# Convolution of a Conformer layer on one Trainium2 chip: squares summed chunk by chunk on TensorE, and the second phase's silus behind the last block

## The chip, the cores and the metric

The kernel runs on the 8 cores of one Trainium2 chip, each with its own sequence of the prompt batch and its own 16 sequences of the sample batch; the cores exchange nothing. The time is that of the slowest core, in microseconds of the device. A core has TensorE (PE, matmuls), VectorE (DVE), ScalarE (ACT), GpSimd (POOL) and SyncE (SP, which only starts DMAs here). Each engine works through a queue of its own in order; semaphores order the queues against each other.

## What is computed

One inference step of a decoder trunk of 4 layers, 1024 wide. Layers 0 and 2 mix by pooling and spatial gating; layers 1 and 3 are Conformer convolutions; each layer is followed by a squared-ReLU MLP. A core has 2048 prompt tokens and 64 sample tokens. The change touches layers 1 and 3:

```python
def conformer_conv_layer(x, hist, g_norm, w_pw1, w_dw, b_dw, ln_g, ln_b, w_pw2):
    h = rmsnorm(x, g_norm)
    z = h @ w_pw1                                   # (B, L, 2*1024)
    glu = z[..., :D_CONV] * jax.nn.sigmoid(z[..., D_CONV:])
    c, new_hist = causal_dwconv(glu, hist, w_dw, b_dw)   # width 31, per channel
    c = jax.nn.silu(layernorm(c, ln_g, ln_b))       # mean and variance over the 1024 channels
    return x + c @ w_pw2, new_hist
```

The layer norm needs, for each token, the mean and the mean square over all 1024 channels, which lie on 8 chunks of 128 partitions.

## The kernel before

Channels lie on partitions, tokens on the free axis. The 2048 prompt tokens are split in four phases r = 0 to 3 of 512 tokens (every fourth token group). `convolve(n)` for n = 0 to 31 handles block n: phase r = n // 8, chunk c = n % 8 of 128 channels. It runs as 36 or 32 matmuls of 32 columns, four side by side (L860), against small diagonal matrices that VectorE builds ahead (`build`, L1418, three buffers, so build(n) waits for the end of block n - 3) from weights that GpSimd loads (`load_wP`). The result lies in one of four PSUM banks.

For each block ScalarE evicts the bank twice: with the bias into `cout(r)` (L1118), and squared into `sqs[n % 4]`, bf16 (L1122, signal `convsq`). For each odd m = n VectorE's `pair(m)` adds the squares of blocks m - 1 and m in place (L1454) and then adds the two convolutions, one from PSUM and one from `cout`, into `msum` (L1456, signal `paired`). TensorE's `sums(m)`, three blocks later in its queue, multiplies both by a matrix of 1/1024, so that four pairs add up to the mean (L872) and the mean square (L874) of a phase. ScalarE then squares the mean (`mean_square`, L1087), VectorE forms the variance (L1462), ScalarE takes ln and exp for the inverse root (`roots`, L1098 and L1102). `cout(r)` is centred on VectorE, two chunks at a time (`minus_mean`, L1467), and multiplied by the root: chunks 0, 1, 4, 5 by VectorE (`times_root`, L1474, signal `cnorm`), the others by GpSimd (`pool_times`, L579, signal `ptimes`). ScalarE's `silu(r, c)` (L1111, signal `silued`) makes the bf16 operand `sil[r % 2]`.

This norm work of phase r - 1 is laid into the blocks of phase r by hand, in the loops over n of `act_c` and `dve_c`. Silus 0 and 1 of phase r - 1 stand behind block c = 7 of phase r, the other six behind c = 0, 1, 2 of phase r + 1; so those of phase 1 are done within phases 2 and 3. Behind the last block TensorE runs `group(r, o)`: the output projection of phase r, 8 groups of 8 matmuls for each phase (L896), with the last two `sums` inside the first groups. VectorE adds each group into X (L1211) and finishes the norm of phase 3 between these additions; then come the sample tokens and the MLP, whose first weights (`load_w1`, L444) take the ring page that held `cout(1)` and so wait for the silus of phase 1. GpSimd's queue carries these loads, the `load_wP` and the `pool_times` in one order.

Of the kernel before, what the change touches and what calls it, by code (L numbers as in the profile page):

```python
# [9 lines left out]
ALU = mybir.AluOpType  # L10
# [83 lines left out]
def write_program(tables):  # L94
# [188 lines left out]
    def ps_sq(r):  # L283
        return 5 + 2 * (r % 2)
# [297 lines left out]
    def pool_c(l):  # L582
        i = l // 2
        POOL.wait_ge(*rooted.at(("c", l, 2)))
        for c in (6, 7):
            if c == 7:
                POOL.wait_ge(*pnormed.at(("c", l, 2, 6)))
            POOL.e.tensor_tensor(out=ptmp, in0=X[:, c, 1024:1536], in1=n_rt[:], op=ALU.mult
                                 ).then_inc(*pnormed.up(("c", l, 2, c, "root")))
            POOL.wait_ge(*pnormed.at(("c", l, 2, c, "root")))  # L590
            POOL.e.tensor_scalar(out=at(2)[:, c, :], in0=ptmp, scalar1=pc(PC_NMIX + 8 * l + c), scalar2=None,
                                 op0=ALU.mult).then_inc(*pnormed.up(("c", l, 2, c)))
        POOL.wait_ge(*hid.at((l - 1, 3, 3, 7)))
        load_wP(l, 0)
        POOL.wait_ge(*cacc.at((l, NB - 1)))
        load_wP(l, 1)
        POOL.wait_ge(*csamp.at((l, "in")))
        POOL.wait_ge(*cvcopy.at((l, "s")))
        POOL.wait_ge(*d_gl.at((l, "p")))
        POOL.e.dma_start(out=pw2, in_=w_pw2_d[i].rearrange("(kc p) n -> p kc n", p=128)).then_inc(*d_pw2.up(l, 16))  # L600
        for r in range(4):
            for p in range(4):
                if r and p == 2:
                    pool_times(l, r - 1, 1)
                if r and p == 3:
                    pool_times(l, r - 1, 3)
                if r and p == 0 and r < 3:
                    POOL.wait_ge(*built.at((l, 8 * r - 1)))
                    load_wP(l, r + 1)
                if r == 3 and p == 1:  # L610
                    POOL.wait_ge(*silued.at((l, 1, 7)))
                    load_w1(l, 0)
        POOL.wait_ge(*conv.at((l, NB - 1)))
        load_w2(l, 0)
        pool_times(l, 3, 1)
        pool_times(l, 3, 3)
        load_w1(l, 1)
        POOL.wait_ge(*silued.at((l, 3, 7)))
        load_w2(l, 1)
# [186 lines left out]
    def pe_c(l):  # L806
# [58 lines left out]
        def sums(m):  # L865

            r, p = m // 8, m % 8 // 2
            if p == 0:
                pe_take(("lm", l, r), centred, (l, r, 3), ps_mean(r))
                pe_take(("lq", l, r), cstat, (l, r), ps_sq(r))  # L870
            PE.wait_ge(*paired.at((l, m)))
            PE.e.matmul(psum[:, ps_mean(r), :], lhsT=mean_b[:], rhs=msum[p % 2], start=(p == 0), stop=(p == 3),  # L872
                        skip_group_check=True)
            PE.e.matmul(psum[:, ps_sq(r), :], lhsT=mean_b[:], rhs=sqs[(m - 1) % 4], start=(p == 0), stop=(p == 3),  # L874
                        skip_group_check=True).then_inc(*lsum.up((l, m)))

        for n in range(32):
# [193 lines left out]
    def act_c(l):  # L1071
        i = l // 2
        ACT.wait_ge(*sacc.at((l, "s")))
        ACT.e.activation(out=sgs[0], in_=psum[:, banks.of["s", l, "s"], :], func=AF.Sigmoid).then_inc(*sigm.up((l, "s")))
        for blk in range(NB):
            ACT.wait_ge(*sacc.at((l, blk)))
            if blk:
                ACT.wait_ge(*glu.at((l, "new", blk - 2) if blk > 1 else (l, "s")))
            ACT.e.activation(out=sgs[(blk + 1) % 2], in_=psum[:, banks.of["s", l, blk], :], func=AF.Sigmoid  # L1079
                             ).then_inc(*sigm.up((l, blk)))  # L1080

        def mean_square(r):
            ACT.wait_ge(*lsum.at((l, 8 * r + 7)))
            if r:
                ACT.wait_ge(*cnorm.at((l, r - 1, 2)))
                ACT.wait_ge(*ptimes.at((l, r - 1, 3)))
            ACT.e.activation(out=n_rt[:], in_=psum[:, ps_mean(r), :], func=AF.Square).then_inc(*meansq.up((l, r)))  # L1087

        def mean_square_s():
            ACT.wait_ge(*lsum.at((l, "s")))  # L1090
            ACT.e.activation(out=rs_s, in_=psum[:, banks.of["ls", l], 0:NS], func=AF.Square).then_inc(*meansq.up((l, "s")))

        def roots(keys):

            for key in keys:
                ap = n_rt[:] if key != "s" else rs_s
                ACT.wait_ge(*cstat.at((l, key) if key != "s" else (l, "s", "var")))
                ACT.e.activation(out=ap, in_=ap, func=AF.Ln, bias=eps_t[:, 0:1]).then_inc(*clog.up((l, key)))  # L1098
            for key in keys:
                ap = n_rt[:] if key != "s" else rs_s  # L1100
                ACT.wait_ge(*clog.at((l, key)))
                ACT.e.activation(out=ap, in_=ap, func=AF.Exp, scale=-0.5).then_inc(*croot.up((l, key)))  # L1102

        def silu(r, c):
            if c // 2 % 2 == 0:
                ACT.wait_ge(*cnorm.at((l, r, c // 2)))
            else:
                ACT.wait_ge(*ptimes.at((l, r, c // 2)))
            if r > 1:
                ACT.wait_ge(*csum.at(("p", l, r - 2, 7)))  # L1110
            ACT.e.activation(out=sil[r % 2][:, c, :], in_=cout(r)[:, c, :], func=AF.Silu,  # L1111
                             scale=pc(PC_CLG + 8 * i + c), bias=pc(PC_CLB + 8 * i + c)).then_inc(*silued.up((l, r, c)))

        for n in range(32):
            r, c = n // 8, n % 8
            ACT.wait_ge(*conv.at((l, n)))
            ps = psum[:, banks.of["cv", l, n], :]
            ACT.e.activation(out=cout(r)[:, c, :], in_=ps, func=AF.Identity, bias=pc(PC_BDW + 8 * i + c)  # L1118
                             ).then_inc(*convw.up((l, n)))
            if n >= 4:  # L1120
                ACT.wait_ge(*lsum.at((l, (n - 4) | 1)))
            ACT.e.activation(out=sqs[n % 4], in_=ps, func=AF.Square, bias=pc(PC_BDW + 8 * i + c)  # L1122
                             ).then_inc(*convsq.up((l, n)))
            if n == 0:
                ACT.wait_ge(*csamp.at((l, "in")))
                ACT.e.activation(out=sqb_s, in_=Ds, func=AF.Square).then_inc(*convsq.up((l, "s")))
            if r > 1 and c < 3:
                silu(r - 2, 2 * c + 2)
                silu(r - 2, 2 * c + 3)
            if r and c == 3:  # L1130
                if r == 1:
                    mean_square_s()
                mean_square(r - 1)
            if r and c == 4:
                roots((0, "s") if r == 1 else (r - 1,))
            if r and c == 7 and r < 3:
                silu(r - 1, 0)
                silu(r - 1, 1)
        mean_square(3)
        roots((3,))  # L1140
        for c in range(8):
            ACT.wait_ge(*cnorm.at((l, "s")))
            ACT.e.activation(out=at(4)[:, c, :], in_=Ds[:, c, :], func=AF.Silu,
                             scale=pc(PC_CLG + 8 * i + c), bias=pc(PC_CLB + 8 * i + c)).then_inc(*silued.up((l, "s", c)))
        for c in range(8):
            silu(2, c)
        ACT.wait_ge(*silued.at((l, 2, 7)))
        act_squares(("f", l, 0), 0)
        act_squares(("f", l, 0), 1)
        for c in range(8):  # L1150
            silu(3, c)
        act_root(("f", l, 0))
        act_squares(("f", l, 1), 0)
        act_squares(("f", l, 1), 1)
        act_root(("f", l, 1))
# [243 lines left out]
    def dve_c(l):  # L1399
# [23 lines left out]
        for blk in range(NB):  # L1423
            c, j = blk // 4, blk % 4
# [23 lines left out]
        def pair(m):  # L1448
# [2 lines left out]
            DVE.wait_ge(*convsq.at((l, m)))  # L1451
            if m >= 5:
                DVE.wait_ge(*lsum.at((l, m - 4)))
            DVE.e.tensor_tensor(out=sqs[(m - 1) % 4], in0=sqs[(m - 1) % 4], in1=sqs[m % 4], op=ALU.add  # L1454
                                ).then_inc(*paired.up((l, m, "squares")))
            DVE.e.scalar_tensor_tensor(out=msum[c // 2 % 2], in0=psum[:, banks.of["cv", l, m], :],  # L1456
                                       scalar=pc(PC_BDW + 8 * i + c), in1=cout(r)[:, c - 1, :], op0=ALU.add, op1=ALU.add
                                       ).then_inc(*paired.up((l, m)))
# [53 lines left out]
        times_root(2, 2)  # L1512
        for o in range(8):
            add(0, o)
            if o == 2:
                variance(3)
            if 3 <= o < 7:
                minus_mean(3, o - 3)
            if o == 5:
                times_root(3, 0)  # L1520
            if o == 7:
                times_root(3, 2)
        for o in range(7):
            add(1, o)
        dve_add_chunks(("f", l, 0))
        add(1, 7)
        for o in range(8):
# [121 lines left out]
```

## Time and profile before

| | |
|---|---|
| Time, median of 3 runs (lowest to highest) | 2775.97 us (2774.93 to 2776.18) |
| Profiled execution: its time | 2798.42 us |
| Profiled execution: span of the slowest core (of all cores) | 2797.4 us (2769.4 to 2797.4) |
| TensorE busy in the span | 2671.8 us, 96% |
| VectorE busy | 1550.2 us, 55% |
| ScalarE busy | 827.8 us, 30% |
| GpSimd busy | 229.6 us, 8% |
| Chain that ended last, by engine | PE 88%, DVE 5%, issue 2%, ACT 2%, DMA 1% |

The profile is of one execution, on its slowest core, core 4. In a list in order of time each row has the start and the length of one instruction, or of several of a kind that follow each other, and in brackets how long its engine stood idle before it and which instruction ended that. Lengths overlap a little with the next row's start, since an instruction is still emptying its pipe when the next begins; matmul lengths most of all. So the cost of one in a row is read from start to start, or from a row with many.

### The profile page before, as it was taken

How to read it: one execution, taken by the hardware profiler on the slowest of the kernel's cores; microseconds unless marked ns; L12 is line 12 of the kernel's file. 1: busy time of each engine (PE TensorE's matmuls, PEld its weight loads, DVE VectorE, ACT ScalarE, POOL GpSimd, SP SyncE). 2: the span in 40 equal slices, each digit the busy share in tenths (PEclk: the TensorE clock that was granted, in tenths of full speed). 3: DMA queues.
4: the chain of work that ended last, by engine and by line, in shares of the span. 5: the costliest groups of instructions: out<-in, count | busy, mean ns of one | idle time of the engine just before them, and what ended most of it. 6: DMA issues, size and time to landing. Idle time of an engine off the chain costs nothing.

```text
span 2797.4 us, 48686 instructions; the slowest of 8 cores (2769.4 to 2797.4 us)
## 1 busy us (share of the span) xinstructions
PE 2671.8 (96%) x19281; PEld 1263.0 (45%) x19281; DVE 1550.2 (55%) x2392; ACT 827.8 (30%) x1210; POOL 229.6 (8%) x217
## 2 busy tenths in 40 slices
PE   4999999999997999999999999999999899999997
PEld 1444444444553444444444444444455344444443
DVE  3666543447668764433567754433665786444346
ACT  3433112123237521121244321121321753111123
POOL 2211000001002100000022200000010120000000
PEclk8789999999999999999999999999999999999998
DMA  9207213040022604123040534123100280214003
GB/s 197 49 12 123 30 32 51 11 78 3 8 43 37 103 1 61 25 37 48 1 61 1 84 51 61 20 41 61 18 10 3 47 121 1 31 30 61 1 16 110
DMA packets 100990, 124.27 MB, mean 44 GB/s; under 512 B 25920, under 2 KB 65472, under 8 KB 100416
## 3 DMA queue, kind: packets, MB, share of 16 engines
q0 software_dynamic: 69008, 95.50, 23.0%
q1 hardware_dynamic: 31760, 25.66, 3.6%
q8 instruction: 158, 2.59, 0.4%
q14 instruction: 64, 0.52, 0.1%
HBM read 206.62 MB, written 14.15 MB: 79 GB/s over the span
## 4 chain that ended last, share of the span: by engine, by line
PE 88%; DVE 5%; issue 2%; ACT 2%; DMA 1%; DVEq 0%; ACTq 0%; SPq 0%; POOLq 0%
PE psum L653 73%; PE psum L825 8%; PE psum L896 4%; PE psum L860 3%; DVE A L1197 1%; DVE A L1186 1%; DMA X<-xT 1%; DMA ring<-ab_w_in 0%; ACT work L970 0%; DVE X L1197 0%; ACT A L1122 0%; PE psum L641 0%; ACT work L1111 0%; DVE A L1456 0%; ACT A L1118 0%
## 5 line engine op out<-in xcount | busy, mean ns | idle before, releaser
L653 PE MATMUL psum<-A,ring 128*128 128x512 bf16 (+1 forms) x6656 | 1196.0, 341 | 8.8 <-DVE A L1323 6.1
L653 PE MATMUL psum<-work,ring 128*128 128x512 bf16 (+1 forms) x5120 | 927.3, 342 | 0.0
L653 PEld LDWEIGHTS psum<-A,ring 128*128 128x128 bf16 x6656 | 552.9, 99 | 631.3 <-issue 84.6
L970 ACT ACTIVATE work<-psum 128x512 f32<-128x512 f32 x528 | 315.1, 597 | 1386.6 <-PE psum L653 1374.6
L1211 DVE TENSOR_TENSOR X<-psum,X 128x512 f32<-128x512 f32 x660 | 451.3, 689 | 406.7 <-PE psum L653 388.8
L1241 DVE TENSOR_TENSOR work<-psum,work 128x512 bf16<-128x512 f32 x528 | 362.5, 691 | 550.1 <-ACT work L970 549.8
L653 PEld LDWEIGHTS psum<-work,ring 128*128 128x128 bf16 x5120 | 431.8, 98 | 482.8
L825 PE MATMUL psum<-A,ring 128*32 128x512 bf16 x4096 | 223.2, 381 | 3.1 <-DVE A L1197 3.1
L1197 DVE SCALAR_TENSOR_TENSOR A<-X,pcols_sb,n_rt 128x512 bf16<-128x512 f32 x252 | 189.7, 775 | 15.3 <-ACT n_rt L955 15.3
L825 PEld LDWEIGHTS psum<-A,ring 128*32 128x32 bf16 x4096 | 119.8, 97 | 105.9 <-issue 5.5
L935 ACT ACTIVATE A<-X 128x2048 bf16<-128x2048 f32 (+1 forms) x77 | 132.9, 1753 | 69.7 <-DVE X L1211 38.0
L444 POOL DMA_DIRECT2D ring<-ffn_w x48 | 42.7, 893 | 1048.6 <-PE psum L653 984.3
L860 PE MATMUL psum<-ring,work 128*32 128x507 bf16 (+8 forms) x2176 | 126.2, 386 | 0.0
L896 PE MATMUL psum<-work 128*128 128x512 bf16 x512 | 112.5, 379 | 0.2
L1186 DVE TENSOR_TENSOR A<-A 128x2048 bf16<-128x2048 bf16 (+1 forms) x129 | 88.5, 687 | 36.4 <-ACT A L935 27.1
L1079 ACT ACTIVATE work<-psum 128x512 f32<-128x512 f32 x64 | 38.0, 598 | 181.5 <-PE psum L825 181.5
L653 PE MATMUL psum<-ring,A 128*128 128x512 bf16 (+1 forms) x272 | 71.1, 426 | 19.1 <-DVE A L1197 13.1
L1432 DVE TENSOR_TENSOR ring<-psum,work 128x512 bf16<-128x512 f32 x64 | 44.2, 691 | 77.6 <-PE psum L825 73.9
L860 PEld LDWEIGHTS psum<-ring,work 128*32 128x32 bf16 x2176 | 57.1, 98 | 66.1 <-issue 16.8
L896 PEld LDWEIGHTS psum<-work 128*128 128x128 bf16 x512 | 49.8, 98 | 61.5 <-issue 2.0
L556 POOL TENSOR_TENSOR work<-work 128x526 f32<-128x526 f32 (+7 forms) x70 | 72.5, 1036 | 18.7 <-ACT work L1052 10.6
L1370 DVE TENSOR_SCALAR work<-work 128x512 bf16<-128x512 f32 (+1 forms) x34 | 36.2, 1120 | 44.7 <-ACT work L1062 44.7
(126 smaller groups left out, 1050.6 us busy)
## 6 DMA issues: line engine op xcount, KB each, us to landing
ring<-ffn_w POOLq DMA_DIRECT2D x32, 1024.0 KB, 16.7
ring<-ffn_w POOLq DMA_DIRECT2D x16, 2048.0 KB, 16.6
ring<-c_w_pw POOLq DMA_DIRECT2D x4, 2048.0 KB, 17.3
yT<-X SPq DMA_DIRECT2D x8, 1024.0 KB, 4.2
ring<-ab_w_in POOLq DMA_DIRECT2D x6, 1024.0 KB, 14.3
X<-xT SPq DMA_DIRECT2D x3, 2048.0 KB, 24.3
ring<-ab_w_out POOLq DMA_DIRECT2D x2, 2048.0 KB, 33.4
work<-c_w_pw POOLq DMA_DIRECT2D x2, 2048.0 KB, 17.7
```

What stands on the lines that cost most here:

```text
L556: POOL.e.tensor_tensor(out=sl(dst, lo, L), in0=sl(cur, lo, L), in1=sl(cur, lo - sh, L - sh), op=ALU.add).then_inc(*summed.up((l, T, g, ste ...
L653: ins = PE.e.matmul(out, lhsT=lhs(k), rhs=rhs(k), start=(k == 0), stop=(k == 7), skip_group_check=True)
L825: ins = PE.e.matmul(parts(psum[32 * q:32 * q + 32, b, :]), lhsT=w[:, k, 32 * blk:32 * blk + 32], rhs=phase(q, k), start=(k == 0), stop=(k ...
L860: ins = PE.e.matmul(psum[32 * j:32 * j + 32, b, d:512], lhsT=dg[:, 9 * j + d, :], rhs=gluP[:, 4 * c + j, 0:512 - d], start=(d == 0), stop= ...
L896: ins = PE.e.matmul(psum[:, b, :], lhsT=pw2[:, k, o * 128:(o + 1) * 128], rhs=sil[r % 2][:, k, :], start=(k == 0), stop=(k == 7), skip_gro ...
L935: ACT.e.activation(out=norm_sq(key, lo, hi), in_=xphase(key[2], lo, hi) if phased(key) else X[:, lo:hi, t.x0:t.x0 + t.n], func=AF.Square). ...
L970: ACT.e.activation(out=rbs[n % 2], in_=psum[:, banks.of["h", l, q, ti, j], :], func=AF.Relu).then_inc(*relued.up((l, q, ti, j)))
L1186: DVE.e.tensor_tensor(out=norm_sq(key, 0, w), in0=norm_sq(key, 0, w), in1=norm_sq(key, w, 2 * w), op=ALU.add).then_inc(*added.up(key + (w, ...
L1197: DVE.e.scalar_tensor_tensor(out=out, in0=x, scalar=pc(norm_gain(key) + c), in1=r, op0=ALU.mult, op1=ALU.mult).then_inc(*normed.up(key + ( ...
L1211: DVE.e.tensor_tensor(out=x, in0=ps, in1=x, op=ALU.add).then_inc(*xnew.up(key))
L1241: DVE.e.tensor_tensor(out=hb[:, j, :] if ti < 4 else hb[:, :, :NS], in0=psum[:, banks.of["h", l, q, ti, j], :] if ti < 4 else smp(psum[:, ...
L1432: DVE.e.tensor_tensor(out=gluP[:, blk, :], in0=ps, in1=sg, op=ALU.mult).then_inc(*glu.up((l, blk)))
```

## The change

1. `pair` no longer adds the squares. `sums` issues two matmuls for them, one for each block of the pair, into the same bank, with a wait of its own for `convsq`: three matmuls of 128x512 instead of two.
2. ScalarE's silus of phase 1 leave the loop over the blocks (two behind block 23, six in phase 3) and stand, all eight, behind the last block and ahead of the mean square of phase 3. Those of phase 0 stay where they were.
3. GpSimd's `load_w1(l, 0)`, which waits for the last of these silus, moves from the multiplies of phase 3's loop to behind the wait for the last block and `load_w2(l, 0)`.
4. On VectorE the variance of phase 3 stands behind addition 4 of the first group instead of 2, the centring behind 5 to 7 and addition 0 of the second group, and the two multiplies by the root behind its additions 1 and 2.

```diff
--- before.py
+++ after.py
@@ -607,11 +607,10 @@
                 if r and p == 0 and r < 3:
                     POOL.wait_ge(*built.at((l, 8 * r - 1)))
                     load_wP(l, r + 1)
-                if r == 3 and p == 1:
-                    POOL.wait_ge(*silued.at((l, 1, 7)))
-                    load_w1(l, 0)
         POOL.wait_ge(*conv.at((l, NB - 1)))
         load_w2(l, 0)
+        POOL.wait_ge(*silued.at((l, 1, 7)))
+        load_w1(l, 0)
         pool_times(l, 3, 1)
         pool_times(l, 3, 3)
         load_w1(l, 1)
@@ -871,7 +870,10 @@
             PE.wait_ge(*paired.at((l, m)))
             PE.e.matmul(psum[:, ps_mean(r), :], lhsT=mean_b[:], rhs=msum[p % 2], start=(p == 0), stop=(p == 3),
                         skip_group_check=True)
-            PE.e.matmul(psum[:, ps_sq(r), :], lhsT=mean_b[:], rhs=sqs[(m - 1) % 4], start=(p == 0), stop=(p == 3),
+            PE.wait_ge(*convsq.at((l, m)))
+            PE.e.matmul(psum[:, ps_sq(r), :], lhsT=mean_b[:], rhs=sqs[(m - 1) % 4], start=(p == 0), stop=False,
+                        skip_group_check=True)
+            PE.e.matmul(psum[:, ps_sq(r), :], lhsT=mean_b[:], rhs=sqs[m % 4], start=False, stop=(p == 3),
                         skip_group_check=True).then_inc(*lsum.up((l, m)))
 
         for n in range(32):
@@ -1124,18 +1126,20 @@
             if n == 0:
                 ACT.wait_ge(*csamp.at((l, "in")))
                 ACT.e.activation(out=sqb_s, in_=Ds, func=AF.Square).then_inc(*convsq.up((l, "s")))
-            if r > 1 and c < 3:
-                silu(r - 2, 2 * c + 2)
-                silu(r - 2, 2 * c + 3)
+            if r == 2 and c < 3:
+                silu(0, 2 * c + 2)
+                silu(0, 2 * c + 3)
             if r and c == 3:
                 if r == 1:
                     mean_square_s()
                 mean_square(r - 1)
             if r and c == 4:
                 roots((0, "s") if r == 1 else (r - 1,))
-            if r and c == 7 and r < 3:
-                silu(r - 1, 0)
-                silu(r - 1, 1)
+            if r == 1 and c == 7:
+                silu(0, 0)
+                silu(0, 1)
+        for c in range(8):
+            silu(1, c)
         mean_square(3)
         roots((3,))
         for c in range(8):
@@ -1451,8 +1455,6 @@
             DVE.wait_ge(*convsq.at((l, m)))
             if m >= 5:
                 DVE.wait_ge(*lsum.at((l, m - 4)))
-            DVE.e.tensor_tensor(out=sqs[(m - 1) % 4], in0=sqs[(m - 1) % 4], in1=sqs[m % 4], op=ALU.add
-                                ).then_inc(*paired.up((l, m, "squares")))
             DVE.e.scalar_tensor_tensor(out=msum[c // 2 % 2], in0=psum[:, banks.of["cv", l, m], :],
                                        scalar=pc(PC_BDW + 8 * i + c), in1=cout(r)[:, c - 1, :], op0=ALU.add, op1=ALU.add
                                        ).then_inc(*paired.up((l, m)))
@@ -1512,16 +1514,16 @@
         times_root(2, 2)
         for o in range(8):
             add(0, o)
-            if o == 2:
+            if o == 4:
                 variance(3)
-            if 3 <= o < 7:
-                minus_mean(3, o - 3)
-            if o == 5:
-                times_root(3, 0)
-            if o == 7:
-                times_root(3, 2)
+            if o > 4:
+                minus_mean(3, o - 5)
         for o in range(7):
             add(1, o)
+            if o == 0:
+                minus_mean(3, 3)
+            if o in (1, 2):
+                times_root(3, 2 * o - 2)
         dve_add_chunks(("f", l, 0))
         add(1, 7)
         for o in range(8):
```

## Rows read from the trace of the kernel before

**Rows 1.** The page, part 4: the chain that ended last, shares of the span by engine

```profile
PE 88%; DVE 5%; issue 2%; ACT 2%; DMA 1%; DVEq 0%; ACTq 0%; SPq 0%; POOLq 0%
```

**Rows 2.** TensorE in order of time, layer 1: start, length, instruction [idle before, who ended it]

```profile
853.40 0.38 PE L872 MATMUL psum<-A,mean_b 128*128 128x512 bf16 x1 [1.22 <-DVE A L1456]
...
853.92 3.78 PE L860 MATMUL psum<-ring,work 128*32 128x512 bf16 x64
860.74 0.38 PE L872 MATMUL psum<-A,mean_b 128*128 128x512 bf16 x1 [3.04 <-DVE A L1456]
...
861.26 3.62 PE L860 MATMUL psum<-ring,work 128*32 128x512 bf16 x64
...
870.14 0.38 PE L872 MATMUL psum<-A,mean_b 128*128 128x512 bf16 x1 [1.17 <-DVE A L1456]
...
878.01 0.38 PE L872 MATMUL psum<-A,mean_b 128*128 128x512 bf16 x1 [3.74 <-DVE A L1456]
...
884.76 0.38 PE L872 MATMUL psum<-A,mean_b 128*128 128x512 bf16 x1 [2.61 <-DVE A L1456]
...
894.16 0.38 PE L872 MATMUL psum<-A,mean_b 128*128 128x512 bf16 x1 [1.17 <-DVE A L1456]
...
900.70 0.38 PE L872 MATMUL psum<-A,mean_b 128*128 128x512 bf16 x1 [2.28 <-DVE A L1456]
...
903.96 0.38 PE L872 MATMUL psum<-A,mean_b 128*128 128x512 bf16 x1 [0.94 <-DVE A L1456]
...
904.38 28.07 PE L896 MATMUL psum<-work 128*128 128x512 bf16 x128
```

**Rows 3.** Line L872 in both layers: what its idle waited for, us and times

```profile
  DVE A L1456: 29.1, 15
  DVE A L1494: 1.5, 2
```

**Rows 4.** TensorE in order of time, layer 3

```profile
2217.11 5.30 PE L860 MATMUL psum<-ring,work 128*32 128x512 bf16 x64
```

**Rows 5.** VectorE in order of time, layer 1

```profile
849.31 2.95 DVE L1418 TENSOR_TENSOR work<-diag_sb,work 128x1152 bf16<-128x1152 bf16 x1
852.18 0.41 DVE L1454 TENSOR_TENSOR A<-A 128x512 bf16<-128x512 bf16 x1
...
857.37 2.56 DVE L1454 TENSOR_TENSOR A<-A 128x512 bf16<-128x512 bf16 x1
...
860.52 1.21 DVE L1474 TENSOR_TENSOR ring<-ring,n_rt 128x1024 f32<-128x1024 f32 x1
...
903.73 2.70 DVE L1474 TENSOR_TENSOR A<-A,n_rt 128x1024 f32<-128x1024 f32 x1
```

**Rows 6.** GpSimd in order of time, layer 1

```profile
856.92 2.73 POOL L579 TENSOR_TENSOR ring<-ring,n_rt 128x1024 f32<-128x1024 f32 x1 [5.29 <-DVE ring L1467]
...
890.48 1.84 POOL L444 DMA_DIRECT2D ring<-ffn_w  x2 [6.81 <-ACT work L1111]
...
902.95 2.40 POOL L579 TENSOR_TENSOR A<-A,n_rt 128x1024 f32<-128x1024 f32 x1 [3.34 <-DVE A L1467]
```

**Rows 7.** ScalarE in order of time, layer 1

```profile
861.82 1.52 ACT L1111 ACTIVATE work<-ring,pcols_sb 128x512 bf16<-128x512 f32 x2 [3.44 <-DVE ring L1474]
...
885.84 1.52 ACT L1111 ACTIVATE work<-ring,pcols_sb 128x512 bf16<-128x512 f32 x2 [3.90 <-DVE ring L1474]
...
906.58 0.60 ACT L1087 ACTIVATE n_rt<-psum 128x512 f32<-128x512 f32 x1 [7.64 <-DVE A L1474]
...
910.38 1.28 ACT L1143 ACT_TABLE_LOAD   x1
...
915.01 5.75 ACT L1111 ACTIVATE work<-A,pcols_sb 128x512 bf16<-128x512 f32 x8 [0.57 <-PE psum L896]
```

**Rows 8.** DMA issues from 800 to 1000 us: KB each, median us from issue to landing

```profile
ring<-ffn_w POOLq DMA_DIRECT2D x4, 1024.0 KB, 14.9
```

**Rows 9.** Engines in a stretch of layer 3: busy (instructions), PEclk, DMA share, GB/s

```profile
2200.00:2226.00 26.00, 21.74 (x336) 9.22 (x332) 23.18 (x28) 21.83 (x34) 6.51 (x3) 0.93 0.09 14
```


## The prediction

> **What bounds the kernel now.** I read the chain that ended last first: TensorE holds 88% of it [rows 1], so time comes back only where TensorE stands still, and every matmul added costs its length. Then I went through TensorE in order of time in the touched stretch, the convolution of layer 1 [rows 2]; the reader should look for the brackets ahead of mean matmuls (L872). There are eight ended by VectorE's L1456, the pair sum whose semaphore the mean matmul waits for: 1.22, 3.04, 1.17, 3.74, 2.61, 1.17, 2.28 and 0.94, together 16.2 us. A ninth, ended by L1494, is half of 1.5 us in two layers [rows 3]. That makes **16.9 us** of idle time in layer 1. Over both layers the same two causes have 29.1 and 1.5 [rows 3], so layer 3 stands idle for 13.7; there two blocks ran slowly (one in rows 4: 5.30 us where 3.62 is usual in rows 2) and filled the other 3.3. One walk serves for both layers.
>
> **Why VectorE is late.** The removed addition of squares (L1454) takes 0.41 us at 852.18 and 2.56 at 857.37 [rows 5]. Laid beside GpSimd's rows, the long one ends at 859.93, just behind GpSimd's multiply (856.92 to 859.65) [rows 6]. L1474 shows the same: 1.21 at 860.52, 2.70 at 903.73 [rows 5], where it ended 1.08 behind GpSimd's end of 905.35 [rows 6]. So does the build of a diagonal (L1418): 2.95 at 849.31, 2.4 times the 1.21 of L1474 for as many elements [rows 5]. All three read two operands from SBUF. The Trainium skill (SBUF — State Buffer, the part on the shared port pair) calls it an exclusive lock between GpSimd and a VectorE instruction with two SBUF inputs, where the loser "fully blocks". By that rule, what now stands behind GpSimd's start inherits the block, and the sum is as below; the row at 903.73 agrees. If L1474 were not blocked, the two new idle times below (0.7 and 0.65) would fall away.
>
> **The change, part by part.**
>
> 1. Added: one matmul of 128x512 for each `sums`, 16 in a layer. 128 in a row took 28.07 us, 0.219 each [rows 2]: **3.5 us** a layer. Its own wait (`convsq`) is over before `paired` can be, since the pair sum waits for it too. From 853.40 to 853.92 two mean matmuls took 0.52 [rows 2]; if a wait between two cost all that is above 0.21, the new one costs 0.31, 5.0 in all. I take 3.5, as it stands between two of its kind.
>
> 2. Removed: 16 additions a layer, about 0.33 us each where nothing blocks (0.41 less the 0.08 by which neighbours overlap), and the block where GpSimd holds. What it gives must be walked. Times are those of the rows; four matmuls ahead of the ninth idle time cost 0.9 with no gain, are in the 3.5, and shift all engines alike.
>  - *1.22 (853.40)*: VectorE is two additions (0.67) earlier, TensorE two matmuls (0.44) later. Left 0.1; TensorE's clock time is 0.45 ahead behind it.
>  - *3.04 (860.74)*: the pair sum stood behind the blocked addition. Now it stands in its place, at 857.37 less two additions: 856.7 instead of 859.9. TensorE started 0.88 behind it, so now at 857.6; it arrives at 857.70 (860.74 less 3.04) less 0.45, 857.25. Left 0.35.
>  - The multiply (L1474 at 860.52) follows at 857.4 and is blocked until GpSimd ends, now 859.0, plus 1.08: 860.1 instead of 861.7. The build behind it ends 0.65 later; TensorE has then done the block between and wants it at 860.1. **New idle 0.7** ahead of L860.
>  - *1.17 (870.14)*: here ScalarE leads. Its silu of 861.82 had waited 3.44 us for that multiply [rows 7]; it starts 1.65 earlier, and with it the mean square, variance and pair sum. TensorE is early too: the mean matmul comes 2.0 us sooner with 1.15 left.
>  - *3.74 (878.01)*: in front of this pair sum a build is blocked, as at 849.31, not the addition. VectorE is 2.3 us ahead, no more. Left 3.2.
>  - *2.61 (884.76)*: like the 3.04, but VectorE is 4.8 us earlier and TensorE has two blocks to run. Left 0. The multiply behind is blocked and the build late: **new idle 0.65**.
>  - *1.17, 2.28, 0.94*: see 3. Left 0.
>
>  Left in all: 0.75 + 0.1 + 0.35 + 0.7 + 1.15 + 3.2 + 0.65 = 6.9. So 16.9 - 6.9 = **10.0 us** come back.
>
> 3. Moved: the eight silus of the second phase. Where they stood, ScalarE waited 3.90 us (885.84) for the blocked multiply before it could evict the next blocks [rows 7]. Without them each block is evicted as it ends, the variance is ready when VectorE asks, and the 1.17 goes; the 2.28 and 0.94 stood behind one more blocked addition. Behind the last block ScalarE was idle for 7.64 us (906.58); eight silus take 5.75 (915.01) and a table 1.28 (910.38), 7.0 in all [rows 7]. The second group of output matmuls needs them, which starts 8 x 8 x 0.219 = 14 us behind the last block, and they are ready at about 8. Cost nothing; with that cover gone, up to 7 us a layer.
>
> 4. On VectorE the variance of the fourth phase goes from behind the third addition to behind the fifth, the last centring and both roots into the second group. The silus that need them wait for that group's last matmul anyway; an estimate with the multiplies at 1.21 and 2.70 [rows 5] puts the last root 5 us ahead of it. Nothing.
>
> 5. On GpSimd the load of w1 (890.48, two issues in 1.84 us [rows 6]) goes behind the last block, the w2 load and the silus, some 10 us later, and stands ahead of two multiplies whose roots are not ready by then. A half lands 14.9 us after issue [rows 8]. TensorE first reads it four groups (55 us) behind the last block; with a w2 load ahead of it in the queues it has landed by 45. Nothing.
>
> **The sum.** 10.0 - 3.5 = 6.5 us a layer, two layers: **13 us**. What follows is TensorE's own work, so it stays won. The profiled execution took 2798.42 us (2797.4 of span and 1.0 around it); less 13 it would be 2785.4. It is 22.45 above the median of the runs, 2775.97, and the stall times in it are semaphore times, not a share of the span, so the same 13 comes off the median: **2763.0 us**.
>
> **Rivals.**
>  - *The clock falls where nothing hides it* (0.15). In layer 3 the 64 matmuls of 2217.11 took 5.30 us, 1.7 more than 3.62 [rows 2, 4], behind a long idle; the granted clock over that stretch is 0.93 [rows 9], so part of it ran at 1.2 GHz. It cost nothing, as TensorE then waited less. With a 3.2 kept and the idle behind it gone, 1.7 is exposed once or twice a layer, 3.4 to 6.7 us in all: 2766 to 2770. The Trainium skill (TensorE: Matmul & The Clock Gate, Part 1) says that the default state is throttled and activity releases it; the trace agrees in that the slow block stands behind an idle.
>  - *The block only moves* (0.07, slower). GpSimd's 2.7 us fall on the multiply and the next build, and TensorE waits for `built` what it no longer waits for `paired`. The added matmuls stand as loss: 2 x 3.5 = 7, 2783. It decides once less than 3.5 of the 16.9 us come back. Against it: a build is asked for at least one block (1.8 us) later than a pair sum.
>  - *About even* (0.11). A third to a half of the 10.0 returns, 3.5 to 5 us a layer, since ScalarE's chain of the third phase is as late as before. 2770 to 2776.
>  - *More* (0.07). The 3.2 and the 1.15 shrink too, up to 4.4 a layer: 2754.
>
> **How the numbers follow.** The forecast (0.60) is 2763, 2757 to 2767 with its own terms (a matmul at 0.22 or 0.31; four left idle times off by 0.7 each). The range, 2755 to 2771, takes in the clock case; the even, the slower and the deepest case are left out, 0.2. A difference under 0.2% (5.6 us) can't be told from no change here. Faster by more: 0.60 + 0.07 + 0.14 of the clock case = 0.81. Within: 0.12. Slower: 0.07.
>
> **What would show it.** Three matmuls in each `sums` and no L1454. Idle ahead of the second phase's mean matmul of 0.4 instead of 3.04; one near 3.2 left in the third phase; none in the fourth. L1474 at 2.7 us or so twice a layer. Eight silus in a row behind the last block, and no idle of TensorE in the groups. The 50.6 us from 853.40 to 903.96 become about 43.5. Wrong if idle of over 1 us appears at L860, if the second group or the first hidden matmul waits, or if the mean matmuls still wait 3 us in the second phase.

## The result, and the profile after

The changed kernel takes **2764.25 us** in its profiled execution and in the median of its runs (lowest 2762.81), against 2775.97 before. The ratio is **0.9958** (95% interval 0.9944 to 0.9972): 11.7 us faster, 7.8 to 15.5 by the interval. Forecast were 2763.0 us and 13 us.

In many executions of every kernel here (of *squares alone*, below, in all of them), some cores show a lower granted clock, in the profiled ones mostly before 780 us or between 1400 and 1800 us and so outside the two convolutions, which makes the slowest core some 20 us longer or more, so I compare kernels by the **median span of the cores whose granted clock was 0.986 or more** and give the ratio of the times with its interval beside it. By that measure it is 2772.0 us before (176 cores, beside the first four experiments) and 2760.8 after (44 cores): 11.2 us.

The page of the changed kernel, busy time by engine and the chain; the first line answers to the table of before and the second to [rows 1]:

```profile
PE 2655.3 (96%) x19313; PEld 1265.3 (46%) x19313; DVE 1535.7 (56%) x2360; ACT 829.3 (30%) x1210; POOL 231.4 (8%) x217
...
PE 88%; DVE 5%; issue 2%; ACT 2%; DMA 1%; DVEq 0%; ACTq 0%; SPq 0%; POOLq 0%
```

VectorE has the 32 instructions less, TensorE 32 more, and nothing at this height shows why it is faster. That stands in TensorE's list in order of time through the convolution of layer 1 (start, length, instruction, idle before it and who ended it), on core 3. It answers to [rows 2]; `sums` is now L871, L874, L876, the convolution L859, the output groups L898:

```profile
790.17 7.90 PE L859 MATMUL psum<-ring,work 128*32 128x512 bf16 x144
...
820.33 0.38 PE L871 MATMUL psum<-A,mean_b 128*128 128x512 bf16 x1 [0.74 <-DVE A L1496]
...
830.05 0.38 PE L871 MATMUL psum<-A,mean_b 128*128 128x512 bf16 x1 [0.43 <-DVE A L1458]
...
834.91 0.38 PE L871 MATMUL psum<-A,mean_b 128*128 128x512 bf16 x1 [0.51 <-DVE A L1458]
835.13 0.38 PE L874 MATMUL psum<-A,mean_b 128*128 128x512 bf16 x1
835.35 0.38 PE L876 MATMUL psum<-A,mean_b 128*128 128x512 bf16 x1
...
838.23 1.90 PE L859 MATMUL psum<-ring,work 128*32 128x512 bf16 x32 [0.67 <-DVE work L1422]
...
845.48 0.38 PE L871 MATMUL psum<-A,mean_b 128*128 128x512 bf16 x1 [1.06 <-DVE A L1458]
...
853.03 0.58 PE L871 MATMUL psum<-A,mean_b 128*128 128x512 bf16 x1 [3.19 <-DVE A L1458]
853.41 0.63 PE L874 MATMUL psum<-A,mean_b 128*128 128x512 bf16 x1
853.84 0.63 PE L876 MATMUL psum<-A,mean_b 128*128 128x512 bf16 x1
854.40 4.51 PE L859 MATMUL psum<-ring,work 128*32 128x512 bf16 x64
...
874.14 0.38 PE L871 MATMUL psum<-A,mean_b 128*128 128x512 bf16 x1
...
874.78 27.79 PE L898 MATMUL psum<-work 128*128 128x512 bf16 x128
```

The reader should see that the 3.04 has become 0.51 and the 2.61, 1.17, 2.28 and 0.94 have gone. What is left is 0.74 + 0.43 + 0.51 + 0.67 + 1.06 + 3.19 = 6.6 us, where the forecast had 6.9. The new idle of 0.67 ahead of L859 is there. The two mean matmuls from 835.13 to 835.35 are 0.22 apart: the added one costs its length and no more. Behind the 3.19 stand slow matmuls, 0.63 long instead of 0.38, and a block of 4.51 instead of 3.62. From first block to the start of the 128 group matmuls it is 84.6 us (790.17 to 874.78); before it was 90.4 (814.02 to 904.38, TensorE's list of that kernel). That is 5.8 us a layer, 11.5 in two. Over the eight cores and both layers of the two executions the same stretch is 90.5 us on the mean before and 84.7 after.

VectorE and GpSimd over the same stretch, in order of time, answer to [rows 5] and [rows 6]:

```profile
826.31 2.93 DVE L1422 TENSOR_TENSOR work<-diag_sb,work 128x1152 bf16<-128x1152 bf16 x1
829.17 0.74 DVE L1458 SCALAR_TENSOR_TENSOR A<-psum,pcols_sb,ring 128x512 bf16<-128x512 f32 x1
...
834.03 0.74 DVE L1458 SCALAR_TENSOR_TENSOR A<-psum,pcols_sb,ring 128x512 bf16<-128x512 f32 x1
834.69 2.72 DVE L1476 TENSOR_TENSOR ring<-ring,n_rt 128x1024 f32<-128x1024 f32 x1
837.33 1.42 DVE L1422 TENSOR_TENSOR work<-diag_sb,work 128x1152 bf16<-128x1152 bf16 x2
...
849.32 2.91 DVE L1422 TENSOR_TENSOR work<-diag_sb,A 128x1152 bf16<-128x1152 bf16 x1
852.15 0.74 DVE L1458 SCALAR_TENSOR_TENSOR A<-psum,pcols_sb,A 128x512 bf16<-128x512 f32 x1
```

```profile
833.58 2.75 POOL L579 TENSOR_TENSOR ring<-ring,n_rt 128x1024 f32<-128x1024 f32 x1 [4.96 <-DVE ring L1469]
...
848.42 3.19 POOL L579 TENSOR_TENSOR ring<-ring,n_rt 128x1024 f32<-128x1024 f32 x1 [11.56 <-DVE ring L1469]
```

The multiply by the root (L1476) has inherited the stretching that the addition had: 2.72 us under GpSimd's 833.58, instead of the 1.21 of [rows 5]. The pair sum (L1458) runs unstretched at 834.03 while GpSimd is at work; it reads one operand from PSUM. The build at 849.32 is as slow as before, and the pair sum behind it is the one for which TensorE waits 3.19 us.

ScalarE behind the last block, which answers to [rows 7]:

```profile
837.51 1.52 ACT L1113 ACTIVATE work<-ring,pcols_sb 128x512 bf16<-128x512 f32 x2 [1.68 <-DVE ring L1476]
...
871.49 1.28 ACT L1113 ACT_TABLE_LOAD   x1
872.79 5.75 ACT L1113 ACTIVATE work<-ring,pcols_sb 128x512 bf16<-128x512 f32 x8
878.45 0.57 ACT L1089 ACTIVATE n_rt<-psum 128x512 f32<-128x512 f32 x1
```

The eight silus fill the gap of 7.64 us and end at 878.5, and TensorE goes through all groups without a gap (its row at 874.78 above).

### The profile page after: what moved, and what is told of

Its sections match the earlier page's. It is cut to its first block, busy times and chain, and to the rows that moved or that the text cites. A ratio compares the mean times of both kernels' runs of the same rounds, so it can differ in the third digit from the quotient of the medians.

```text
span 2763.2 us, 48744 instructions; the slowest of 8 cores (2759.5 to 2763.2 us)
## 1 busy us (share of the span) xinstructions
PE 2655.3 (96%) x19313; PEld 1265.3 (46%) x19313; DVE 1535.7 (56%) x2360; ACT 829.3 (30%) x1210; POOL 231.4 (8%) x217
## 4 chain that ended last, share of the span: by engine, by line
PE 88%; DVE 5%; issue 2%; ACT 2%; DMA 1%; DVEq 0%; ACTq 0%; SPq 0%; POOLq 0%
PE psum L652 72%; PE psum L824 8%; PE psum L898 4%; PE psum L859 3%; DVE A L1190 1%; DVE A L1201 1%; DMA X<-xT 1%; ACT work L972 0%; DMA ring<-ab_w_in 0%; DVE X L1201 0%; DVE work L1322 0%; PE psum L640 0%; DVE A L1327 0%; DVE A L1343 0%; PE psum L871 0%
## 5 line engine op out<-in xcount | busy, mean ns | idle before, releaser
L652 PE MATMUL psum<-A,ring 128*128 128x512 bf16 (+1 forms) x6656 | 1179.7, 338 | 8.8 <-DVE A L1327 6.1
L1201 DVE SCALAR_TENSOR_TENSOR A<-X,pcols_sb,n_rt 128x512 bf16<-128x512 f32 x252 | 190.7, 779 | 15.5 <-ACT n_rt L957 15.5
L859 PE MATMUL psum<-ring,work 128*32 128x507 bf16 (+8 forms) x2176 | 124.8, 382 | 1.3 <-DVE work L1422 1.3
L898 PE MATMUL psum<-work 128*128 128x512 bf16 x512 | 112.2, 379 | 0.0
L859 PEld LDWEIGHTS psum<-ring,work 128*32 128x32 bf16 x2176 | 56.6, 97 | 67.3 <-issue 17.8
L898 PEld LDWEIGHTS psum<-work 128*128 128x128 bf16 x512 | 49.9, 98 | 60.8 <-issue 0.8
L640 PE MATMUL psum<-A,ones_b 128*128 128x512 bf16 (+1 forms) x43 | 15.1, 354 | 42.7 <-DVE A L1190 35.3
## 6 DMA issues: line engine op xcount, KB each, us to landing
X<-xT SPq DMA_DIRECT2D x3, 2048.0 KB, 24.6
```

Source lines behind the costliest of these rows:

```text
L652: ins = PE.e.matmul(out, lhsT=lhs(k), rhs=rhs(k), start=(k == 0), stop=(k == 7), skip_group_check=True)
L859: ins = PE.e.matmul(psum[32 * j:32 * j + 32, b, d:512], lhsT=dg[:, 9 * j + d, :], rhs=gluP[:, 4 * c + j, 0:512 - d], start=(d == 0), stop= ...
L898: ins = PE.e.matmul(psum[:, b, :], lhsT=pw2[:, k, o * 128:(o + 1) * 128], rhs=sil[r % 2][:, k, :], start=(k == 0), stop=(k == 7), skip_gro ...
L1201: DVE.e.scalar_tensor_tensor(out=out, in0=x, scalar=pc(norm_gain(key) + c), in1=r, op0=ALU.mult, op1=ALU.mult).then_inc(*normed.up(key + ( ...
```

## The experiments

Three theories stood against each other. *The hold*: GpSimd's multiplies stretch VectorE's instructions that read two SBUF operands, and what stands behind the stretched one is late; the change pays because it takes one such instruction out from ahead of the pair sum. *The load*: VectorE simply has too much to do, and any instruction less would help as much. *The silus*: their old place held up ScalarE, and moving them is what pays. All runs below were compared with the kernel before on the same chip; the first four, the next four and the last ran on three different chips, and the kernel before has the same span on each to 0.1 us, so spans are also compared across them. Spans are medians of the cores at 0.986 or more, as told above, with how many there were.

| kernel | median span (cores) | against before | ratio of the times, 95% interval |
|---|---|---|---|
| before, beside the first four | 2772.0 (176) | | |
| squares alone | 2762.6 (46) | -9.4 | 1.002 (0.9986 to 1.0054) |
| silus alone | 2766.65 (84) | -5.35 | 0.9958 (0.9924 to 0.9991) |
| before, GpSimd's multiplies short | 2751.55 (24) | -20.5 | none |
| changed, one square matmul | 2755.95 (42) | -16.1 | 0.9989 (0.995 to 1.0028) |
| before, beside the next four | 2771.9 (232) | | |
| changed, again | 2760.8 (80) | -11.1 | 0.9959 (0.9928 to 0.9989) |
| changed, GpSimd's multiplies short | 2749.35 (64) | -22.6 | 0.9965 (0.993 to 1.0001) |
| first multiply later | 2755.05 (66) | -16.9 | 0.9992 (0.9962 to 1.0021) |
| both multiplies later | 2753.7 (76) | -18.2 | 0.996 (0.9923 to 0.9997) |
| before, beside the last | 2771.9 (101) | | |
| and the first phase's silus later | 2746.55 (52) | -25.35 | 0.9945 (0.9903 to 0.9986) |

The intervals of the last column are too wide for differences of a few us, so the readings below rest on the spans and on TensorE's rows. The spans have no interval of their own; the cores of one kernel scatter by 1.3 to 2 us (standard deviation).

### Squares alone

```diff
 (kernel before)
+            PE.wait_ge(*convsq.at((l, m)))
+            PE.e.matmul(... rhs=sqs[(m - 1) % 4], start=(p == 0), stop=False ...)
+            PE.e.matmul(... rhs=sqs[m % 4], start=False, stop=(p == 3) ...)
-            DVE.e.tensor_tensor(out=sqs[(m - 1) % 4], in0=sqs[(m - 1) % 4], in1=sqs[m % 4], op=ALU.add)
```

> The kernel before with the first part of the change alone: no addition of squares on VectorE, three matmuls in each sums; the silus, loads and the tail stay where they were. My theory: the blocked additions of the second and third phase were the main loss, so most of the gain is here. In the third and fourth phase ScalarE still waits for the blocked multiply before it evicts, so the 1.2 us ahead of the fourth phase's mean matmul stays and some 0.5 comes behind it: 1.8 us a layer less gained than the whole change. Expected 8 us faster than before (ratio 0.9971), idle ahead of the second phase's mean matmul about 0.5 instead of 3.0. Rival, that the silus' place is the main thing and the squares an even trade: 0 to 2 us faster.

Measured 9.4 us under before, where 8 were expected: 1.8 us less than the whole change over both layers, where I had said 1.8 a layer. TensorE's list on core 0 shows the second phase cured and a remainder in the fourth:

```profile
832.73 0.38 PE L875 MATMUL psum<-A,mean_b 128*128 128x512 bf16 x1 [0.72 <-DVE A L1457]
...
865.70 0.38 PE L875 MATMUL psum<-A,mean_b 128*128 128x512 bf16 x1 [0.48 <-DVE A L1457]
```

(On this core the records of most first matmuls of `sums` are missing; both numbers have its 0.22 in them, so they stand for 0.50, which answers to the 0.51 above, and for 0.26, which is up to 0.6 on other cores.) The 1.2 that I had said would stay in the fourth phase fell to that remainder. The squares are most of the gain; an even trade they are not.

### Silus alone

```diff
 (changed kernel)
-            PE.e.matmul(... rhs=sqs[m % 4] ...)           # two matmuls in sums, as before
+            DVE.e.tensor_tensor(out=sqs[(m - 1) % 4], in0=sqs[(m - 1) % 4], in1=sqs[m % 4], op=ALU.add)
```

> The changed kernel with the addition of squares and two matmuls in each sums as before: the silus of the second phase behind the last block, the load and the tail as changed. My theory: nothing changes until the fourth phase (idle of 1.22, 3.04, 1.17, 3.74 and 2.61 us as before); there the variance comes 2.9 us sooner, the 1.17 goes and most of the 2.28. VectorE's lead of 2.9 us is the cap: 5 to 6 us faster over two layers (ratio 0.998). Rival, that the silus cost nothing where they stood: no change.

Measured 5.35 us. TensorE's list on core 4, the second to the fourth phase:

```profile
834.07 0.38 PE L871 MATMUL psum<-A,mean_b 128*128 128x512 bf16 x1 [3.05 <-DVE A L1457]
...
851.34 0.38 PE L871 MATMUL psum<-A,mean_b 128*128 128x512 bf16 x1 [3.74 <-DVE A L1457]
...
858.09 0.38 PE L871 MATMUL psum<-A,mean_b 128*128 128x512 bf16 x1 [2.61 <-DVE A L1457]
...
871.54 0.38 PE L871 MATMUL psum<-A,mean_b 128*128 128x512 bf16 x1 [1.02 <-DVE A L1457]
...
874.79 0.38 PE L871 MATMUL psum<-A,mean_b 128*128 128x512 bf16 x1 [0.94 <-DVE A L1457]
```

The idle times of the second and third phase are those of the kernel before (on most other cores a slow block stands behind one of them, and the one or two idle times behind it are shorter by about as much); in the fourth the 1.17 has gone and the 2.28 is 1.02. The two halves measured alone add up to 14.75, the whole to 11.2. They overlap in the fourth phase: once VectorE is early, ScalarE's lateness costs less, as the remainder of 0.26 in the run before shows.

### GpSimd's multiplies short, in the kernel before

```diff
+        w = 8 if r < 3 else 512
-        two = cout(r)[:, 2 * g:2 * g + 2, :]
+        two = cout(r)[:, 2 * g:2 * g + 2, 0:w]
```

> The kernel before; GpSimd's multiplies by the root work on 8 of 512 tokens in the first three phases, so that these values are left unscaled (that part of the layer norm is left out); its instructions and semaphores all stay. If GpSimd's hold on a shared path is what stretches VectorE's two-operand instructions (my theory), no addition of squares is above 0.5 us and no build above 0.8, and of the 16.9 us of idle in a layer some 5 are left: 20 to 25 us faster (2752 us, ratio 0.991). If VectorE is merely loaded with its own work, the additions keep their 2.5 us here and there, the idle stays near 16 us and the time within 2 us of before.

The kernel leaves most of GpSimd's scaling out, so that its multiplies are there but short. Measured 20.5 us, inside what the hold predicted and ten times the other. VectorE's instructions in the stretch by line (count, then busy us, mean ns, idle), core 4:

```profile
L1419 DVE TENSOR_TENSOR work<-diag_sb,A 128x1152 bf16<-128x1152 bf16 x16 | 12.0, 753 | 6.8 <-PE psum L861 6.8
...
L1455 DVE TENSOR_TENSOR A<-A 128x512 bf16<-128x512 bf16 x16 | 6.7, 419 | 0.0
```

The addition of squares has a mean of 419 ns, not the 820 of the kernel before over the same 16 (its row of the same view is below), and the build 753, not 887:

```profile
L1418 DVE TENSOR_TENSOR work<-diag_sb,A 128x1152 bf16<-128x1152 bf16 x16 | 14.1, 887 | 6.8 <-PE psum L860 6.8
L1454 DVE TENSOR_TENSOR A<-A 128x512 bf16<-128x512 bf16 x16 | 13.1, 820 | 0.0
```

So with all its additions in place VectorE keeps up far better, and the idle in a layer is 7.2 us (0.74, 0.18, 1.92, 1.61, 0.48, 1.17, 0.16, 0.94) instead of 16.9; I had said 5. Load alone as the cause falls. 9.7 of the 16.9 us of idle were GpSimd's doing; the other 7.2 go with VectorE's and ScalarE's own work in its order. The edit also brings the scaled chunks to ScalarE sooner, which is not the same as the hold; but where ScalarE waited long, in the kernel before, it was for VectorE's L1474 (3.44 and 3.90, [rows 7]) and not for GpSimd's L579.

### One square matmul, in the changed kernel

```diff
-            PE.e.matmul(... rhs=sqs[(m - 1) % 4], start=(p == 0), stop=False ...)
-            PE.e.matmul(... rhs=sqs[m % 4], start=False, stop=(p == 3) ...)
+            PE.e.matmul(... rhs=sqs[m % 4], start=(p == 0), stop=(p == 3) ...)
```

> The changed kernel with one of the two square matmuls of each sums left out, so the squares of half the chunks are missing from the variance. It prices the added matmuls, 3.5 us a layer if TensorE paid for each. My theory: between the middle of the first two phases and the idle of 3.2 us in the third, VectorE and ScalarE set the pace and hide about 7 of the 16; 9 x 0.22 = 2 us a layer are paid, so 4 us faster than the changed kernel: 2760 us, ratio to before 0.9943. If all were paid, 7 us: 2757 (0.9933); if an added matmul cost 0.31 with its wait, the same or a little more.

Measured 4.85 us under the changed kernel's 2760.8 (2755.95). Expected were 4. The 32 matmuls of 0.219 are 7.0 us, so two thirds of them are paid and a third is hidden, most of it in the second and third phase, where the idle grows as the matmuls go (7.5 us a layer instead of 6.6): on core 6 it is 3.62 (with 0.22 of a missing record) ahead of the mean matmul that waited 3.19. The block behind it is slow in this kernel too, on every core and in both layers.

```profile
851.62 0.38 PE L874 MATMUL psum<-A,mean_b 128*128 128x512 bf16 x1 [3.62 <-DVE A L1456]
851.93 5.30 PE L859 MATMUL psum<-ring,work 128*32 128x512 bf16 x64
```

### The changed kernel again, and with GpSimd's multiplies short

> The changed kernel as it is, beside the next three on one chip. Expected as before: 11 to 12 us faster than the kernel before (ratio 0.9958), with an idle of 3.2 us in the third phase of both layers and a slow block of 4.5 to 5.3 us behind it.

Again 11.1 us, and the same idle times to 0.01.

> The changed kernel with GpSimd's multiplies by the root on 8 of 512 tokens in the first three phases (the others stay unscaled: that part of the layer norm is left out). If what is left of the idle (6.6 us a layer) comes from GpSimd's hold, the 0.4, the 0.5, the 0.7 at L859 and most of the 3.2 go, no block is slow, and some 3 us a layer are left: 9 us faster than the changed kernel. If the changed kernel is by now bound by the amount of VectorE's own work, the 3.2 stays and it is 0 to 3 us faster.

The edit is that of the short multiplies above. Measured 11.45 us under the changed kernel, where 9 were expected. On core 0 only two idle times beside the 0.74 are left in layer 1, 1.38 and 1.28 (each with 0.22 of a missing record in it), and no block is slow:

```profile
840.45 0.38 PE L875 MATMUL psum<-A,mean_b 128*128 128x512 bf16 x1 [1.38 <-DVE A L1459]
845.87 0.38 PE L875 MATMUL psum<-A,mean_b 128*128 128x512 bf16 x1 [1.28 <-DVE A L1459]
```

So the hold, with the slow blocks that stand behind its idle, was still worth some 11 us in the changed kernel: the change had moved it from the addition to the multiply, and left it at the builds.

### Multiplies behind the pair sum

```diff
 (changed kernel, VectorE's loop over the blocks)
             if r and c == 5:
                 minus_mean(r - 1, 1)
-                times_root(r - 1, 0)
             ...
             if r and c == 7:
+                times_root(r - 1, 0)
                 minus_mean(r - 1, 3)
```

> The changed kernel; VectorE's first multiply by the root of each phase (times_root(r - 1, 0)) goes from block 5 to block 7, behind the build. The build and the pair sum of block 6 then come before GpSimd's multiply has the shared path for long, or right behind it. My walk: the 3.2 us of idle in the third phase fall to 0 to 1, another 1.3 appears two blocks later, the slow block goes: 2 to 3 us a layer, 5 us faster than the changed kernel (2759 us). Rival: GpSimd's hold falls on the build of block 6 itself, now first in line; idle at the build in place of idle at the pair sum, no change.

Measured 5.75 us under the changed kernel, as walked, but not at the places that I named. The 3.19 is gone entirely and no 1.3 appears behind it; 2.34 stands two blocks ahead, where the 1.06 was, and the slow block stands behind that:

```profile
843.21 0.38 PE L871 MATMUL psum<-A,mean_b 128*128 128x512 bf16 x1 [2.34 <-DVE A L1458]
844.21 4.99 PE L859 MATMUL psum<-ring,work 128*32 128x512 bf16 x64
...
856.57 1.90 PE L859 MATMUL psum<-ring,work 128*32 128x512 bf16 x32 [0.48 <-DVE work L1422]
```

My reading is that TensorE had become earlier and met ScalarE's chain; the last run tests it. Of the rival (the hold falls on the build of that block) there is no trace: that build, at 845.91, starts just ahead of GpSimd's multiply at 846.15 and takes 0.75.

```diff
-            if r > 1 and c == 0:
+            if r > 1 and c == 1:
                 times_root(r - 2, 2)
```

> As the run before, and the multiply of chunks 4 and 5 (times_root(r - 2, 2)) behind the build of block 1 instead of ahead of it. It should take away the idle of 0.7 us at the convolution (it waits for that build), and make ScalarE's silu and its chain 0.7 later, so that the 1.1 of the next mean matmul grows by as much: within 1 us of the run before. If it is 1.5 us a layer faster, the chain of ScalarE is not what sets the second phase.

Measured 1.35 us under the run before, a little more than the 1 us that I had allowed. The idle at L859 is gone, and the 2.34 is 2.45. That agrees with ScalarE's chain as what sets this wait; the next run shows it.

### And the first phase's silus later

```diff
 (the run before, ScalarE's loop over the blocks)
-            if r == 2 and c < 3:
-                silu(0, 2 * c + 2)
-                silu(0, 2 * c + 3)
             ...
+            if r == 2 and c > 4:
+                silu(0, 2 * c - 8)
+                silu(0, 2 * c - 7)
```

> The kernel of the run before (both multiplies later), and ScalarE's six silus of the first phase that stood behind blocks 0 to 2 of the third phase go behind blocks 5 to 7, after the roots. Theory: the idle of 2.4 us that is left in that phase is ScalarE's chain (a silu waits for the multiply that GpSimd blocks, the evictions and the mean square wait behind the silu), as it was for the silus that the change moved. Then the 2.4 falls to under 1, the slow block behind it goes, and 1.5 to 3 us a layer are won: the cores' spans some 4 us under those of the run before, near 2750. Rival: the wait is VectorE's own work, and the idle stays at 2 or more and the time within 1 us.

Measured **7.15 us** under the run before, nearly twice what I said; its lowest time is 2749.4 us and the spans of its profiled execution are 2744 to 2749 on all eight cores. TensorE's list on core 7:

```profile
821.65 0.38 PE L871 MATMUL psum<-A,mean_b 128*128 128x512 bf16 x1 [0.74 <-DVE A L1496]
...
852.61 0.38 PE L871 MATMUL psum<-A,mean_b 128*128 128x512 bf16 x1 [0.16 <-DVE A L1458]
...
868.25 0.38 PE L871 MATMUL psum<-A,mean_b 128*128 128x512 bf16 x1 [0.19 <-DVE A L1458]
...
868.90 27.79 PE L898 MATMUL psum<-work 128*128 128x512 bf16 x128
```

Three idle times, 1.1 us in all, no slow block, and 77.4 us from the first block (791.49) to the groups instead of 84.6. Moving ScalarE's silus alone takes the 2.45 away, so ScalarE's chain was the wait, and VectorE's own work was not. The gain of 3.6 a layer is larger than the 2.45 because the slow block behind it goes too: in the run before it took 5.05 instead of 3.62. This version beats both kernels, 14 us under the changed one by the spans. GpSimd's multiplies are whole in it (2.76 us at 833.19), and a build under that one still takes 2.27 (834.29): the hold is there and stands where nobody waits for it.

## Where the prediction held, and the step that failed

- *The step that failed: the clock, which the sum put at nothing.* The walk kept an idle of 3.2 us in the third phase, left TensorE at full pace behind it, and so had it wait once more, 0.65 us, at the convolution; the slow block stood only among the rivals, at 0.15. In the row list above it is the other way round: behind the idle of 3.19 the three matmuls of `sums` start 0.38 to 0.56 apart and the next 64 take 4.51 us instead of 3.62, so TensorE reaches that build late instead of waiting for it. From 853.03 to the next mean matmul at 858.84 it is 5.8 us, and from there to the one after it, at 863.14, 4.3. The granted clock over 846 to 860 is 0.88, so part of this stretch ran at 1.2 GHz:

```profile
846.00:860.00 14.00, 10.81 (x144) 4.20 (x146) 14.00 (x13) 7.98 (x14) 5.97 (x2) 0.88 0.01 2
```

 (Busy of PE, PEld, DVE, ACT, POOL, then PEclk, DMA share, GB/s.) The same execution also has the case that the walk described. On four of its cores the block of layer 3 is not slow, and there the predicted idle stands, here on core 1:

```profile
2201.61 0.38 PE L871 MATMUL psum<-A,mean_b 128*128 128x512 bf16 x1 [3.19 <-DVE A L1458]
...
2202.34 3.62 PE L859 MATMUL psum<-ring,work 128*32 128x512 bf16 x64
...
2209.19 1.90 PE L859 MATMUL psum<-ring,work 128*32 128x512 bf16 x32 [0.64 <-DVE work L1422]
```

 In the two profiled executions of the changed kernel, eight cores and two layers each, 23 of 32 stretches have the slow block and no such idle, and the other 9 have an idle of 0.63 to 0.65 and no slow block. Without it the stretch from first block to group matmuls takes 83.9 us every time, 6.4 under before, where 6.5 were forecast; with it, 84.4 to 86.9. On the mean that is 0.7 us a layer, 1.3 to 1.5 in two, and it is most of what lies between 13 and 11.2 to 11.7. The Trainium skill (TensorE: Matmul & The Clock Gate, Part 1) has the throttled state as the default, which activity releases; the slow block behind an idle agrees with it.
- *Held: what bounds the stretch.* TensorE waited for VectorE's pair sum; the idle in layer 1 went from 16.9 to 6.6 us (forecast 6.9), and the two layers gave 11.2 to 11.7 us (forecast 13). What the changed kernel's L871 waited for in both layers, to be laid beside [rows 3], is 10.4 us in place of 29.1:

```profile
  DVE A L1458: 10.4, 8
  DVE A L1496: 1.5, 2
```

- *Held: the hold, and that the multiply inherits it.* The runs with short multiplies show it by taking it away: 20.5 us in the kernel before, 11.45 in the changed one. The multiply took 2.72 under GpSimd, and the new idle at the convolution is 0.67, said 0.7. The Trainium skill (SBUF — State Buffer, the part on the shared port pair) has it that a VectorE instruction with two SBUF inputs contends with a GpSimd instruction that reads SBUF, and one with at most one such input does not; the trace agrees in both (2.72 at 834.69; the pair sum with its PSUM operand 0.74 at 834.03). One comparison was off: the blocked build of 2.95 was set against another instruction's 1.21, and its own length where nothing blocks is 0.75.
- *Held: the price of a matmul*, 0.22 us, 16 a layer; the run with one less shows 4.85 of 7.0 us paid, and most of the rest hidden under idle that is then counted as idle, as the walk did.
- *Held: the silus cost nothing behind the last block*, and the load and the tail neither. The landing was off: the w1 halves and the others behind them now take 24.6 us in the middle (said 14.9), since they follow the w2 load at once. Issued at 879.35 they are in well before TensorE's first hidden matmul at 928.88.
- *Off: the term "1.22, left 0.1".* It is 0.43. I had VectorE two additions earlier. It was one: at 823.37 the build waited 0.24 us for the block that frees its buffer, and the multiply behind started 4.85 us behind the ninth idle time's matmul, as before (825.18 from 820.33; 848.17 from 843.32), since ScalarE's root waits for sums that are now a matmul longer. The next idle time, 0.51 instead of 0.35, is another matter: the 64 matmuls ahead of it took 3.62 (830.79) where they had taken 3.78 (853.92), so TensorE came 0.16 sooner. That the stretch without a slow block still gave 6.4 for 6.5 is in part luck, small errors against each other.
- *The rivals.* The clock case came in below the size that I gave it (3.4 to 6.7 us; it was 1.3 to 1.5), so the time stayed near the forecast though the case that I had at 0.15 is the common one. The block that only moves is half true: it moved, and onto the very instructions named, yet a build has a block of TensorE's work in front of it, and an idle of 0.67 and one of 0.64 were the whole price.

## What to carry to other kernels

Before counting an instruction of VectorE at its mean, look for rows of the same line that differ several times over, and lay them beside GpSimd's rows: here a 0.42 us addition stood for 2.5 us because of what ran elsewhere. Then it is the order that pays, more than the count: put what another engine waits for ahead of the two-operand SBUF work that will be held, and put work that nobody waits for (silus, multiplies by the root) behind it. Three such moves won another 14 us without taking out one instruction.

## What the runs showed that I had not expected

- An idle of 2.3 us of TensorE was already followed by a block at the lower level (4.99 us instead of 3.62), while in layer 1 of the kernel before idle times of 3.04 and 3.74 were not; in its layer 3 one of 3.05 was (5.30, [rows 4]). After the 3.19 of the changed kernel it came in 23 of 32 cases. What decides it was not settled.
- What it costs depends on what stands behind it. In the kernel before the stretch of layer 1 on core 4, where no 64 matmuls take over 3.78 us, and that of layer 3, where two such groups take 5.30, both last 90.4 us: later waits took it up. In the changed kernel it costs 0.5 to 3.0 us each time.
- From the changed kernel to the last run the gain is larger than the idle that went: 14.2 us over two layers, for 6.6 - 1.1 = 5.5 us of idle in each. Slow blocks fit the other 3.2: an idle time that is taken out takes its slow block with it.
